# A router on raw rows, and expert transfers that begin place by place

**Profile.** How to read it: one execution, slowest core, us unless ns; L and a number is a source line. 1 busy time by engine, 2 the same in 40 slices (tenths; PEclk the granted TensorE clock), 3 DMA queues, 4 the chain that set the end, 5 groups by cost and what they waited for, 6 DMA issues and landing times.

```text
span 1077.2 us, 14406 instructions
## 1 busy us (share of the span) xinstructions
PE 996.4 (92%) x5708; PEld 772.2 (72%) x5708; DVE 643.3 (60%) x1270; ACT 379.9 (35%) x590; POOL 71.4 (7%) x111
## 2 busy tenths in 40 slices
PE   5999989999999999989999998999966889999985
PEld 5867779999999867779999997956756334444432
DVE  5798579898765698478898657334647511111112
ACT  5233534433433143534444337246332221111111
POOL 0202000000000002000100001001810000000000
PEclk9999989999996999999999998999985999999998
DMA  9624275675535424187786573022029799999994
GB/s 368 248 81 158 86 301 225 247 282 222 197 149 195 157 79 186 60 340 280 305 351 272 195 293 131 1 78 78 2 95 412 312 410 408 357 385 399 421 422 164
DMA packets 30151, 251.85 MB, mean 234 GB/s; under 512 B 3857, under 2 KB 3985, under 8 KB 5649
## 3 DMA queue, kind: packets, MB, share of 16 engines
q1 hardware_dynamic: 30096, 251.14, 58.9%
HBM read 250.08 MB, written 1.05 MB: 233 GB/s over the span
## 4 chain that ended last, share of the span: by engine, by line
PE 87%; DVE 4%; DMA 3%; ACT 3%; issue 2%; POOL 1%; SPq 0%; DVEq 0%; POOLq 0%
PE bank L674 17%; PE bank L676 17%; PE bank L675 17%; PE bank L665 10%; PE bank L1220 10%; PE bank L1236 6%; DMA blocks_w<-in_experts 2%; PE bank L1197 1%; PE bank L1179 1%; PE bank L689 1%; DMA m<-in_w_in 1%; PE bank L1031 1%; PE bank L712 1%; ACT m L1549 1%; ACT scratch L1603 0%
## 5 line engine op out<-in xcount | busy, mean ns | idle before, releaser
L674 PE MATMUL bank<-h_h,fw_h 128*128 128x256 f32 x704 | 197.0, 280 | 7.4 <-issue 7.4
L676 PE MATMUL bank<-h_h,fw_l 128*128 128x256 f32 x704 | 196.5, 279 | 0.0
L675 PE MATMUL bank<-h_l,fw_h 128*128 128x256 f32 x704 | 196.4, 279 | 0.0
L1929 DVE TENSOR_TENSOR fw_l<-blocks_w,fw_h 128x1024 fp32r<-128x1024 f32 x132 | 156.2, 1218 | 4.3 <-ACT fw_h L1413 4.3
L674 PEld LDWEIGHTS bank<-h_h,fw_h 128*128 128x128 f32 x704 | 134.0, 190 | 9.7 <-issue 8.0
L675 PEld LDWEIGHTS bank<-h_l,fw_h 128*128 128x128 f32 x704 | 134.1, 190 | 1.7
L676 PEld LDWEIGHTS bank<-h_h,fw_l 128*128 128x128 f32 x704 | 133.9, 190 | 0.0
L1413 ACT ACTIVATE fw_h<-blocks_w 128x1024 fp32r<-128x1024 f32 x132 | 129.8, 1051 | 5.5 <-DMA blocks_w<-in_ffn 5.5
L1220 PE MATMUL bank<-m,scratch 128*64 128x512 f32 (+1 forms) x352 | 98.5, 594 | 2.8 <-DMA m<-in_experts 2.8
L1972 DVE SCALAR_TENSOR_TENSOR m<-m,scratch 128x512 f32<-128x512 f32 x128 | 90.1, 745 | 0.0
L1439 ACT ACTIVATE acts<-bank 128x256 f32<-128x256 f32 x44 | 16.9, 385 | 203.3 <-PE bank L676 203.3
(11 more groups left out here) (388 smaller groups left out, 1829.2 us busy)
## 6 DMA issues: line engine op xcount, KB each, us to landing
m<-in_experts SPq DMA_DIRECT2D x56, 1024.0 KB, 11.0
blocks_w<-in_ffn SPq DMA_DIRECT2D x22, 2048.0 KB, 7.9
blocks_w<-in_experts SPq DMA_DIRECT2D x40, 1024.0 KB, 11.4
m<-in_w_ada SPq DMA_DIRECT2D x24, 1024.0 KB, 8.2
m<-in_w_in SPq DMA_DIRECT2D x11, 2048.0 KB, 9.5
blocks_w<-in_ffn SPq DMA_DIRECT2D x22, 1024.0 KB, 4.8
m<-in_w_out SPq DMA_DIRECT2D x6, 2048.0 KB, 7.4
blocks_w<-in_w_in SPq DMA_DIRECT2D x2, 2048.0 KB, 20.3
```

Of the source, the lines that this page charges most:

```text
L674: pe.matmul(out_, xh, wh, start=first and i == 0, stop=False, skip_group_check=True)
L675: pe.matmul(out_, xh, wl, start=False, stop=False, skip_group_check=True)
L676: ins = pe.matmul(out_, xl, wh, start=False, stop=last and i == n - 1, skip_group_check=True)
L1929: dve.tensor_tensor(fw_l[:, slot, at], blocks_w[:, slot, at], f32(fw_h[:, 1 - slot, at]), ALU.subtract)\
```

**Old kernel.**

| what | value |
|---|---|
| time, median of 3 runs | 1081.52 us (1081.04 to 1081.78) |
| the profiled execution's own time | 1078.93 us |
| its span in the profile | 1077.2 us |
| mean granted TensorE clock | 0.964 of full speed |
| busy: PE, DVE, ACT, POOL | 996.4, 643.3, 379.9, 71.4 us |
| read from HBM | 250.08 MB, 233 GB/s over the span |

**Task.**

```python
x = x + gate1 * rmsnorm_2(y, g_post_mix)          # y: the output projection
h = modulate(rmsnorm_2(x, g_pre_ffn), shift2, scale2)
x = x + gate2 * rmsnorm_2(hier_moe(h), g_post_ffn)

def hier_moe(h):
    g_logits = h @ w_router_group + b_router_group              # 4 groups
    p_group = softmax(g_logits); g_sel = argmax(g_logits)
    p_sel = take_along_axis(p_group, g_sel)
    e_logits = (h @ w_router_expert + b_router_expert)          # 4 groups x 4 experts
    e_sel = take_along_axis(e_logits, g_sel)
    top_v, top_i = top_k(e_sel, 2)
    w_top = softmax(top_v) * p_sel
    combine = ...                                  # w_top at the two experts, 0 elsewhere
    y = 0
    for e in range(16):
        a = silu(h @ w_gate[e]) * (h @ w_up[e])
        y = y + combine[..., e, None] * (a @ w_down[e])
    return y
```

**Change tried.** The router takes x itself: TensorE transposes raw rows of x as soon as each half is ready, multiplies them by router weights that were scaled beforehand by the modulation, in four column groups, and sums the four parts with one more product; the row's root mean square enters as a factor at the end, the shift as a bias worked out beforehand. Groups and experts are picked by comparing all pairs of a set of four. The first two weight transposes move into pass 0, and pass 0 waits for its gathered tiles one by one. The loads of the first ring places wait separately: places 0 to 3 for the heads, 4 for half of the output projection, 6 for its end; the ring's order of places changes.

```diff
@@ buffers @@
-        ring = [m[:, s, :] for s in range(4)] + [flat[:, s * 4096:(s + 1) * 4096] for s in range(3)]
+        ring = [flat[:, s * 4096:(s + 1) * 4096] for s in range(3)] + [m[:, s, :] for s in (2, 3, 1, 0)]
@@ SyncE @@
+                            if h == 0 and n == 0:
+                                sec.ready(sp, f"o{MH - 1}1")
+                            if h == 0 and n == 4:
+                                sp.wait_ge(out_half, 1)
+                            if h == 0 and n == 6:
+                                sec.ready(sp, "wo3")
...
-            sec.ready(sp, "wo3")
@@ TensorE @@
-            out_proj2((4, 5, 6, 7), True, False)
+            ins = out_proj2((4, 5, 6, 7), True, False)
+            ins.then_inc(out_half, 1)
...
+            sec.done(chain(to("rc")[:, 0:NG + NE], [(modc[:, 2, k, 0:1].to_broadcast([P, P]), w_rt[:, k, :]) for k in range(KD)]), "rc")
...
-            transposes2("t2", XN + 5, xn2)
...
-                sec.done(chain(to(f"rt{t}")[:, 0:NG + NE], [(h_rt[:, k, t * P:(t + 1) * P], w_rt[:, k, :]) for k in range(KD)]),
-                         f"rt{t}")
+            def rows_of_x(t):
+                pe.wait_ge(x_ready, 2 + t + 1)
...
+                        ins = pe.transpose(to(job)[:, k * P:(k + 1) * P], x[:, t, c:c + P], ident)
+            def partial_logits(t):
...
+                    ins = pe.matmul(to(f"rp{t}")[32 * g:32 * (g + 1), 0:P], w_all[:, k, :], xT[:, k, t * P:(t + 1) * P],
+                                    start=k < 4, stop=k >= 4, skip_group_check=True)
+            def logits(t):
...
+                sec.done(pe.matmul(to(f"rt{t}")[:, 0:NG + NE], partial[:, t, :], w_sel[:, 0:NG + NE],
+                                   start=True, stop=True), f"rt{t}")
+            rows_of_x(0)
+            partial_logits(0)
+            rows_of_x(1)
+            logits(0)
+            partial_logits(1)
+            logits(1)
...
-            sec.done(chain(to("rank")[:, 2 * NE:3 * NE], [(ones, chosen[:, t, :]) for t in range(NT)]), "rank")
+            sec.room(pe, "count")
+            sec.done(chain(to("count")[:, 0:NE], [(ones, chosen[:, t, :]) for t in range(NT)]), "count")
...
+                        if p == 0 and kind == 0 and k % 2 == 0:
+                            sec.arrived(pe, f"first{k // 2}")
...
-                if p == 0:
-                    for c in range(4):
-                        sec.arrived(pe, f"first{c}")
...
-            pe.wait_ge(first_weights, 1)
-            for n in range(2):
-                transposed_choice(f"first_sT{n}", n)
@@ ScalarE @@
-            modulated("t2", h_rt, 2, 0, pieces=(0, 1))
+            row_squares(0)
+            of_rows(0, 0)
+            of_rows(0, 1)
+            rounded_rows(0)
+            row_squares(1)
+            of_rows(1, 0)
+            for t in range(NT):
+                copy(f"rp{t}", partial[:, t, :], to(f"rp{t}")[:, 0:P])
+            rounded_rows(1)
@@ VectorE @@
+            S.did(dve.tensor_reduce(w_sel, ident.rearrange("p (g c) -> p c g", g=4), AX.X, ALU.add))
...
+            S.then(dve.tensor_tensor(w_all[:, :, 0:NG + NE], w_rt, modc[:, 3, :, 0:1].to_broadcast([P, KD, NG + NE]), ALU.mult))
...
+            rest_of_rows_of_x(0)
+            copy("t2_11", xT[:, 4:8, P:2 * P], to("t2_11")[:, :].rearrange("p (k q) -> p k q", k=4))
...
+                sec.moved(dve.scalar_tensor_tensor(logit[:, t].rearrange("p s e -> p (s e)"), to(f"rt{t}")[:, 0:NG + NE],
+                                                   rstd[:, t:t + 1], b_all, ALU.mult, ALU.add), f"rt{t}")
...
-            first_max(gsel, t1, logit[:, :, 0:NG], NG)
...
-            first_max(p1, t1, el, NE)
...
-            first_max(p2, t2, el, NE)
-            dve.tensor_tensor(chosen, p1, p2, ALU.add).then_inc(chosen_ready, 1)
...
+            S.then(dve.tensor_tensor(versus, sets(logit).unsqueeze(2).to_broadcast(by_e), sets(logit).unsqueeze(3).to_broadcast(by_e),
+                                     ALU.subtract))
+            S.then(dve.tensor_tensor(versus, versus, ties.unsqueeze(1).to_broadcast(by_e), ALU.is_gt))
+            S.then(dve.tensor_reduce(sets(above), versus, AX.X, ALU.add))
+            S.then(dve.tensor_scalar(gsel, above[:, :, 0, :], 0.5, None, ALU.is_lt))
+            dve.scalar_tensor_tensor(by_group, above[:, :, 1:, :], 1.5, gsel.unsqueeze(3).to_broadcast([P, NT, NG, EPG]),
+                                     ALU.is_lt, ALU.mult).then_inc(chosen_ready, 1)
...
+            rest_of_rows_of_x(1)
```

More of the change, by code:

```diff
@@ L105, with next_choices @@
 GATHERED = {0: range(0, 4), 1: range(4, 8)}
+def next_choices(p):
+    return (0, 1) if p == 0 else (p + 1,) if p + 1 not in (MAIN, NPASS) else ()
 def layer_banks():
@@ L163, in second_banks @@
     b.add(7, "hT1")
[L164 to L167, removed]
+    b.add(5, "rc")
+    for t in range(NT):
+        b.add(4 + 2 * t, f"t2_{t}0")
+        b.add(5 + 2 * t, f"t2_{t}1")
+        b.add(t, f"rp{t}")
+        b.add(2 + t, f"rt{t}")
     b.add(2, "rank")
+    b.add(3, "count")
     for n in range(4):
         b.add(4 + n, f"first{n}")
-    b.add(6, "first_sT0")
-    b.add(7, "first_sT1")
     for p in range(NPASS):
@@ L180, in second_banks @@
         b.add(6, f"eh{p}")
-        if 0 < p < NPASS - 1 and p + 1 != MAIN:
-            b.add(7, f"es{p + 1}")
+        for n in next_choices(p):
+            b.add(7, f"es{n}")
         b.add(4, f"eD{p}0")
@@ L398, in build @@
         nq, rq2 = again.take(NT), again.take(NT)
-        logit, expert_l, pick1, pick2 = (again.take(NT, NG + NE) for _ in range(4))
-        gd, ge, gsel = (again.take(NT, NG) for _ in range(3))
-        t1, t2, t3, t4 = (again.take(NT) for _ in range(4))
+        logit, diff, above = (again.take(NT, NG + 1, EPG) for _ in range(3))
+        gsel, best, b_all = again.take(NT, NG), again.take(NT, NG + 1), again.take(NG + NE)
+        t1, t2, w_sel, ties = again.take(NT), again.take(NT), again.take(32), again.take(EPG, EPG)
         chosen, comb, place = again.take(NT, NE), again.take(NT, NCHUNK), again.take(NT, NCHUNK)
@@ L445, in build @@
         xm_h, z_h, u_h = rest_flat[:, 8192:12288], rest_flat[:, 0:4096], w_l[:, 0, :]
-        h_rt = Region(scratch, N_SCRATCH, ctx_at).take(KD, T)
+        xT = Region(scratch, N_SCRATCH, xn2_at).take(KD, T)
+        squared = Region(scratch, N_SCRATCH, cb_at).take(NT, D)
+        after_out = Region(scratch, N_SCRATCH, ft_at)
+        w_all, partial = after_out.take(KD, 32), after_out.take(NT, P)
         fP = Region(scratch, N_SCRATCH, xn2_at).take(4, 512)
@@ L497, in build @@
         wo_hi, wo_lo, y_hi, y_lo = sem("wo_hi"), sem("wo_lo"), sem("y_hi"), sem("y_lo")
-        g_diff, g_exp, e_diff, e_exp, first_weights = (sem("g_diff"), sem("g_exp"), sem("e_diff"), sem("e_exp"),
-                                                       sem("first_weights"))
+        e_diff, e_exp, first_weights = sem("e_diff"), sem("e_exp"), sem("first_weights")
+        out_half, xh_ready = sem("out_half"), sem("xh_ready")
         piece_in = [[sem(f"piece{n}{h}_in") for h in range(2)] for n in range(RING)]
@@ L1135, in out_proj2 @@
                         sec.done(ins, f"wo{n}")
+                return ins
             pe.wait_ge(wo_lo, 5)
-            out_proj2((4, 5, 6, 7), True, False)
+            ins = out_proj2((4, 5, 6, 7), True, False)
+            ins.then_inc(out_half, 1)
             for p in range(2):
@@ L1147, in _ @@
                 sec.done(ins, f"hT{p}")
+            pe.wait_ge(router_in, 32)
+            layer_results(1).arrived(pe, "mod")
+            sec.room(pe, "rc")
+            sec.done(chain(to("rc")[:, 0:NG + NE], [(modc[:, 2, k, 0:1].to_broadcast([P, P]), w_rt[:, k, :]) for k in range(KD)]), "rc")
             pe.wait_ge(wo_lo, 9)
@@ L1151, in _ @@
                 out_proj2((h, h + 1), False, h + 2 == MH)
-            transposes2("t2", XN + 5, xn2)
[L1153 to L1156, removed]
-                sec.room(pe, f"rt{t}")
-                sec.done(chain(to(f"rt{t}")[:, 0:NG + NE], [(h_rt[:, k, t * P:(t + 1) * P], w_rt[:, k, :]) for k in range(KD)]),
-                         f"rt{t}")
+            sec.arrived(pe, "rc")
+            def rows_of_x(t):
+                pe.wait_ge(x_ready, 2 + t + 1)
+                for b in range(2):
+                    job = f"t2_{t}{b}"
+                    sec.room(pe, job)
+                    for k in range(4):
+                        c = (4 * b + k) * P
+                        ins = pe.transpose(to(job)[:, k * P:(k + 1) * P], x[:, t, c:c + P], ident)
+                    sec.done(ins, job)
+            def partial_logits(t):
+                for b in range(2):
+                    sec.arrived(pe, f"t2_{t}{b}")
+                sec.room(pe, f"rp{t}")
+                for k in range(KD):
+                    g = k % 4
+                    ins = pe.matmul(to(f"rp{t}")[32 * g:32 * (g + 1), 0:P], w_all[:, k, :], xT[:, k, t * P:(t + 1) * P],
+                                    start=k < 4, stop=k >= 4, skip_group_check=True)
```

(130 more changed lines are left out.)

**Outcome.** The kernel now needs 0.92% less time.

The changed kernel took 1071.77 us (median of 5 runs, 1067.53 to 1072.42) against 1081.52 us before: ratio 0.9908, 95% interval 0.989 to 0.9926. In a second series on another occasion the same two kernels took 1069.23 and 1082.07 us, ratio 0.9882 (0.9857 to 0.9906). The change is faster by about 1%.

What follows compares the result with a forecast made beforehand. A serial chain from output projection to pass 0, then expert transfers and TensorE, bound it. Logits 6.5, selection 3.7, rank products 0.7 and pass 0's front 2 us, half repaid, together 12 us: 1069.5 us, range 1065 to 1075.

Steps and rivals of the forecast that it cites:

- Starting pass 0 sooner would alone leave it short of weights: Expert pass 0: without earlier transfers, a sooner start lacks weights, as the 14.7 MB ring was full just before it.
- both halves are needed: Router and transfers together give 12 us: transfers alone fill a ring nobody empties, the router alone leaves pass 0 short.
- The early transfers: Ring loads after the heads end at 768: four places load 32 us earlier, ring full near 805, before pass 0.
- the transfers alone would bring nothing: Expert transfers before pass 0: alone they would fill a ring that nobody empties.
- The logits: Router: the second half's logits at about 813 instead of 819.5, 6.5 us sooner.
- Selection and ranking: Router after logits: 24 DVE operations become six or seven, saving 3.7 us; rank products net 0.7 us after row rounding.
- From the selection matrices to pass 0: Front of pass 0: two weight transposes and the wait for the last gathered tile leave it, 2 us.
- the repayment inside pass 0: Inside expert pass 0: half of the 2 us taken from its front is paid back.
- The slide: After pass 0 starts: same queue and passes, last transfer 23.7 us long; their shape just slides 12 us.
- The way to a slower kernel: Router to pass 0: TensorE stays at lower clock, copies wait behind squares on ScalarE; 1085 us; slower given 0.05.

**Why the prediction was right in the time, and which of its steps failed.**

Forecast were 1069.5 us (1065 to 1075), by 12 us gained up to and in expert pass 0 and a rest that slides along. Measured were 1071.77 us; in the traces pass 0 starts 14.49 us sooner and 3.25 us of that are lost in it. The main cause of the gain is the shorter router: with the router alone, the transfers begun as before, the kernel took 1071.74 us, ratio 0.989; with the transfers alone 1082.42 us, ratio 1.0002. The router alone does all of it that these runs can resolve.

**The step that failed: "Starting pass 0 sooner would alone leave it short of weights", so that both halves are needed.** The forecast took from the trace that the ring of weights (seven places, 14.7 MB) was full just before pass 0, and treated a full ring as something that pass 0 needs. It does not: pass 0's first products need two of seven places. The rates of the kernel before showed the answer: from about 834 to 840 us, around the start of pass 0, its transfers stood, as the ring was full and nothing had been used. A queue that stands for a full ring has lead to give away. With the early transfers undone and pass 0 at 826.5 us, 21.2 us behind the first transfer, the stream ran at 419 to 425 GB/s from 805 to 910 us without a gap and was then stopped by a full ring around the end of the first single-expert pass; TensorE's largest waits for weights came to 2.6 us, as with the early transfers, and lay in the last pass. The early transfers only moved the standing: they filled the ring by about 806 us and then stood till pass 0 used it. They began 28 us sooner (772.06 for 800.28 us), where the forecast had 32, and nothing hung on it. That the transfers alone would bring nothing was forecast, and held.

**The logits, forecast 6.5 us sooner, came 8.6 us sooner** (810.9 us for 819.5). From the moment the second half of x is complete (805.5 us in both kernels) the forecast allowed 7.5 us to the logits, and 5.4 were needed. The transposes of that half took the 2 us that it gave them (1.90). For the partial logits (the products with the scaled router weights) it named no price, and they turned out short. Before, 32 records of products of 128x128 weights with 20 columns took 7.0 us, 0.22 us each. Now only the 16 records of the second half of the rows stand behind it, and with weights 32 columns wide in four column groups they take 1.12 us on the chain; those of the first half take 1.08 us, 0.07 us each, at a granted clock of 0.52 over 802 to 812 us (0.50 over 812 to 820 us before, so the clock did not help). Single durations do not show this; they are 0.42 us now and 0.38 us before; the starts do. The lines, before and after:

```profile
L665 PE MATMUL bank<-scratch x32: 372/381/381, 812.5 to 819.1; 128*128 128x20 f32 x32
```

```profile
L1192 PE MATMUL bank<-scratch x32: 390/421/423, 804.9 to 809.4; 128*32 128x128 f32 x32
```

The transposes of this stretch, over the same 128 columns but with the full array, take 0.235 us each (8 in 1.88 us), so the records in four groups lie 3.5 times as densely. The loads of the narrower weights are shorter too (median 163 ns for 333 ns before); no run separates the share of the groups from that of the loads. The Trainium skill, TensorEngine Tiling (Array Packing), section Performance Considerations, puts a stationary operand of 32 columns at four-fold column tiling; by that an estimate for 16 records at the transposes' pace is a quarter of 3.8 us, 0.9 us, and the trace's 1.08 us roughly agrees.

**Selection and ranking, forecast 4.4 us together, gave 4.1 us** (from the logits to the selection matrices 3.67 us, 7.77 us before). Up to the rank products the gain was 3.24 us where 3.7 were forecast, from there on 0.86 us where 0.7 were. Five operations over 8 to 160 elements per partition replace more than twenty over 2 to 32: an operation over 160 elements took 0.33 us, one over 8 elements 0.17 us. Twenty times the elements took twice the time, so at these sizes the number of operations counts for more than their size. The rounding of x (1.2 us) stands in front of the places (each row's position in its expert's list) on VectorE, as the forecast had it. Of the ten records of rank products (2.32 us from 812.79 us) the places wait for the first six only, the other four being the counts; these six end at about 814.2 us, an estimate by six tenths of the 2.32 us, and the rounding ends at 814.3 us. The Trainium skill, VectorE: DVE Perf Modes, section on the TRN2 errata, says that operations on SBUF sources pay a fixed cost per instruction; the 0.17 us over 8 elements beside 0.33 us over 160 agree with that.

**From the selection matrices to pass 0: forecast 2 us, measured 1.8 us** (7.01 for 8.82 us). Pass 0 begins directly behind the last gather (the product that fetches rows for an expert).

**The second step that failed: the repayment inside pass 0, for the work moved into it, was forecast at half of those 2 us and was 3.25 us**, more than the move out of the front had brought. The two weight transposes cost TensorE 0.4 us each; but they took turns in one PSUM bank behind the last gathered tile, so TensorE waited 0.96 us for its eviction and 0.93 us for that of the first transpose, and VectorE's work behind them ran late, so that pass 1 waited another 0.5 us for an output bank. Given banks of their own and issued earlier, they cost nothing: pass 0 took 28.30 us, as before the change (28.29), and the kernel 1065.31 us, ratio 0.9846. What the bank and what the order brings was not separated.

**The slide held.** From the start of pass 1 to the wait for the last transfer it took 172.29 us after and 172.23 us before.

**The way to a slower kernel did not come about.** The forecast held it possible that short products keep TensorE at its lower clock into the gathers and pass 0. The granted clock was 0.60 from the projection's end to pass 0, so about as low as the 0.62 before. From the first to the last start of the 32 gather records it took 5.28 us, 5.54 us before, and the first 64 products of pass 0 took 13.88 us in both traces.

In sum, on the traces: 8.58 + 4.10 + 1.81 us up to pass 0, less 3.25 us in it, is 11.24 us, and the spans differ by 11.4 us. The forecast had 12. That it came so close is in part luck: 2.1 us too little for the logits and 2.25 us too little for the repayment cancel. The measured medians differ by 9.75 us (12.84 us in a second series); two traces of the changed kernel lie 2.5 us apart ahead of the change (the projection ended at 800.3 us in one and at 802.9 us in the other), so the medians decide no finer than that.

**What to carry to other kernels.**

A ring that is full before its first use has lead to spare: earlier transfers then bring nothing, and an earlier consumer may cost nothing; what counts is whether the queue ever lacks work that the consumer then waits for. In a serial stretch of small operations count operations and hand-offs before elements, and look for products whose narrow side can lie in column groups. Work that moves from the front of a stage into it wants a free bank and a place where its engine waits anyway; here, without them, it came back larger (3.25 us for 1.8).

**What was not expected of the hardware.**

Sixteen records of float32 products with 32-column weights in four column groups took 1.08 us, 68 ns apart, at a granted clock near half of full speed, while records over the same number of columns on the full array lay 235 ns apart. And the six executions traced ended the output projection between 800.3 and 805.2 us, with all of that spread there before 700 us, though the edits change no operation that early; the two traces of the very same kernel were 2.5 us apart at the projection's end.
